# The first 128 columns of w_in on ScalarE's DMA queue, and dummy products around TensorE's first transposes

### Which function is being tuned?

```python
def _mixer(x, pool_prev, conv_prev, start_pos, w_in, w_pool_map, pool_scale, conv_w, w_out):
    h = jnp.einsum('btd,de->bte', x, w_in)        # 1024 -> 2048 columns
    v, gate_b, gate_c, xc = ...                   # four parts of 512 columns
    # v: trailing means over windows 2/4/8/16, minus v, one 128x128 map per window, scaled
    # u = gate_c * xc; causal convolution of width 3; times gate_b
    y = jnp.einsum('bte,ed->btd', jnp.concatenate([pool_out, conv_out], axis=-1), w_out)
    return y, new_pool, new_conv

def _layer(x, ...):
    m, new_pool, new_conv = _mixer(x, ...)
    x = _layer_norm(DEEPNORM_ALPHA * x + m, ln1_g, ln1_b)
    # top-1 of 4 expert groups, then top-2 of its 8 experts, SwiGLU with 1024 -> 512 -> 1024
    f = _hier_moe(x, ...)
    return _layer_norm(DEEPNORM_ALPHA * x + f, ln2_g, ln2_b), new_pool, new_conv
```

### What was edited?

Chunk 0 of `w_in` is no longer loaded by SyncE after three of the tokens' tiles. ScalarE issues it as its first instruction, on its own queue, while SyncE issues the five tiles one after another. TensorE multiplies the identity by itself (128x128, f32, into a bank that is not read): 8 times before the first transposes, 6 times after the third tile's, and 8 times more once chunk 0 has landed. The helper for such products moves up and takes the bank as an argument; its earlier callers keep bank 2.

```diff
@@ block.sync
-            for j in range(3):
-                load_x(j)
-            load_values(0)
-            for j in range(3, NT):
+            for j in range(NT):
                 load_x(j)
             for c in range(1, NG):
                 load_values(c)
@@ block.tensor
             pe.wait_ge(consts_made, 1)
+
+            def keep_warm(products, bank=2):
+                for _ in range(products):
+                    pe.matmul(ps[:, bank, 0:P], ident[:, :], ident[:, :], start=True, stop=True)
...
+            keep_warm(8, 7)
             for j in range(3):
                 turn_x(j)
+            keep_warm(6, 7)
+            pe.wait_ge(value_loaded[0], 16)
+            keep_warm(8, 7)
...
-            def keep_warm(products):
-
-                for _ in range(products):
-                    pe.matmul(ps[:, 2, 0:P], ident[:, :], ident[:, :], start=True, stop=True)
@@ block.scalar
+            act.dma_start(win_a[:, :, 0:P], w_in.rearrange("(p k) c -> p k c", k=KD)[:, :, 0:P]).then_inc(value_loaded[0], 16)
```

### What did one profiled run look like?

The page is one execution under the profiler, slowest core; times in us unless marked ns, Lnnn a source line. Parts: engine busy times, 40 slices in busy tenths (PEclk is TensorE's granted clock), DMA queues, the critical chain, the costliest instruction groups (busy, mean ns, idle before and its releaser), DMA issues.

```text
span 696.4 us, 10578 instructions
## 1 busy us (share of the span) xinstructions
PE 598.3 (86%) x4194; PEld 413.3 (59%) x4194; DVE 307.1 (44%) x785; ACT 217.7 (31%) x316; POOL 160.0 (23%) x187
## 2 busy tenths in 40 slices
PE   5999999999999999999999777777788677768783
PEld 5999999977886555555555344444444444445351
DVE  3454286615567415354535243333333433333544
ACT  3242313401122314534453242414323232424040
POOL 1000000000000323344243323332222232233333
PEclk8899999999999999999999999999999999999998
DMA  9990330746199999999999999999999999999991
GB/s 248 259 336 18 135 121 1 300 186 271 61 360 423 329 415 417 416 417 419 421 417 414 416 417 420 421 420 422 421 420 420 419 419 418 421 418 418 420 405 64
DMA packets 45786, 236.07 MB, mean 339 GB/s; under 512 B 13700, under 2 KB 18308, under 8 KB 28888
## 3 DMA queue, kind: packets, MB, share of 16 engines
q1 hardware_dynamic: 32191, 220.92, 78.8%
q0 software_dynamic: 12688, 11.78, 5.1%
q10 hardware_dynamic: 857, 2.67, 1.0%
HBM read 238.22 MB, written 30.20 MB: 385 GB/s over the span
## 4 chain that ended last, share of the span: by engine, by line
PE 43%; DMA 33%; SPq 16%; DVE 5%; issue 1%; ACT 1%; POOL 0%; POOLq 0%; DVEq 0%; ACTq 0%
DMA blocks<-in_w 24%; PE ps L548 14%; PE ps L723 11%; SPq L401 10%; PE ps L605 7%; DMA eleventh_block<-in_w 7%; PE ps L744 6%; SPq L405 4%; DMA blocks<-in_w_in 1%; PE ps L634 1%; PE ps L709 1%; PE ps L732 1%; PE ps L618 1%; SPq L425 1%; DVE blocks L1283 1%
## 5 line engine op out<-in xcount | busy, mean ns | idle before, releaser
L723 PE MATMUL ps<-blocks,ln 128*64 128x256 f32 x1952 | 224.8, 383 | 45.6 <-DMA blocks<-in_w 44.1
L723 PEld LDWEIGHTS ps<-blocks,ln 128*64 128x64 f32 x1952 | 151.6, 138 | 120.2 <-issue 67.9
L744 PE MATMUL ps<-blocks,hT 128*64 128x512 f32 x480 | 111.0, 604 | 22.1 <-DMA blocks<-in_w 21.3
L744 PEld LDWEIGHTS ps<-blocks,hT 128*64 128x64 f32 x480 | 32.8, 138 | 82.0 <-issue 52.8
L1018 ACT ACTIVATE std<-rstd,eps 128x1 f32<-128x1 f32 x32 | 9.4, 294 | 211.6 <-DVEq L1570 211.5
L1538 DVE SCALAR_TENSOR_TENSOR h_rows<-silu,slot_gate,ps 128x256 f32<-128x256 f32 x33 | 15.8, 480 | 97.2 <-PE ps L723 97.0
L1126 POOL DMA_INDIRECT out<-prev,final_row x32 | 32.1, 1002 | 86.8 <-DVE prev L1576 85.9
L1122 POOL DMA_INDIRECT prev<-first_outputs,final_row x32 | 34.0, 1062 | 77.6 <-DMA first_outputs<-ye,first_row 46.7
L548 PE MATMUL ps<-xT_high,w_in_high 128*128 128x288 f32 x256 | 42.3, 309 | 4.7 <-ACT w_in_high L827 3.5
L968 ACT ACT_TABLE_LOAD x30 | 38.5, 1283 | 20.8 <-PE ps L723 20.4
L1549 DVE TENSOR_TENSOR ye<-ye,ps 128x512 f32<-128x512 f32 x16 | 11.0, 688 | 71.8 <-PE ps L744 71.8
(11 more groups left out here) (242 smaller groups left out, 765.6 us busy)
## 6 DMA issues: line engine op xcount, KB each, us to landing
blocks<-in_w SPq DMA_DIRECT2D x86, 2048.0 KB, 43.2
eleventh_block<-in_w SPq DMA_DIRECT2D x8, 2048.0 KB, 44.8
blocks<-in_w_in SPq DMA_DIRECT2D x3, 2048.0 KB, 10.0
blocks<-in_w_out SPq DMA_DIRECT2D x2, 2048.0 KB, 7.8
blocks<-in_w SPq DMA_DIRECT2D x4, 1024.0 KB, 37.6
x_tok<-in_x_prompt SPq DMA_DIRECT2D x4, 512.0 KB, 5.4
blocks<-in_w_in SPq DMA_DIRECT2D x4, 512.0 KB, 11.9
first_outputs<-in_x_prompt SPq DMA_DIRECT2D x4, 512.0 KB, 8.3
```

Of the source, the lines that this page charges most:

```text
L723: mm = pe.matmul(ps[64 * g:64 * g + 64, bank, 0:FH], x, w[:, k, g * FH:(g + 1) * FH], start=(k == 0), stop=(k == KD - 1))
L744: mm = pe.matmul(ps[64 * g:64 * g + 64, BY, :], hT[:, k % 2, k // 2 * SLOTS:(k // 2 + 1) * SLOTS], w[:, k, g * DH:(g + 1) * DH], start=(k ...
```

### What were the times without the change?

| | |
|---|---|
| time, median of 3 | 695.56 us |
| profiled execution: its time, its span | 698.17 us, 696.4 us |
| PE busy, share of the span | 598.3 us, 86% |
| granted TensorE clock, mean | 0.982 |
| PE from 60 to 160 us | busy for 100.00 us, clock 1.00 |
| DMA from 160 to 690 us | busy share 0.96, 392 GB/s |
| load of a tile of 128 tokens, issue to landing, median of 4 | 5.4 us |
| load of the tile of 64 tokens, issued at 3.78 us | lands 11.3 us later |
| load of a 128-column chunk of w_in, median of 4 | 11.9 us |

### What did the forecast say?

The first 28 us were taken as bound by chunk 0's landing, its rounded copy and the projection. Savings of 0.4 + 2.8 + 0.8 = 4.0 us took 695.6 to 691.6 us, range 688.6 to 694.8.

### Did it help?

Run time went up by 0.76%.

The changed kernel takes 700.87 us (median of 4, 698.27 to 701.77) against 694.39 us before (median of 4): a ratio of 1.0076 [1.0039, 1.0114]; the brackets hold the 95% interval. Run again beside other kernels it gave 700.12 us against 693.76 us, a ratio of 1.0096 [1.0066, 1.0127]. The forecast was 691.6 us.

What follows compares the result with a forecast made beforehand.

Steps and rivals of the forecast that it cites:

- Chunk 0 should land by about 10 us: Start of the kernel: chunk 0, issued some 1.5 us earlier beside the tokens, lands by about 10 us instead of 11.85 us.
- the first half: First half of the projection with chunk 0, 24 products: forecast to start at about 12.6 us, 0.4 us earlier, at 2.4 GHz.
- They may slip by half a microsecond: The 24 token transposes, 4.75 us ending at 9.5 us, may end half a microsecond later through sharing the DMA engines.
- The 14 dummies behind them add 2.8 us: TensorE after the 24 transposes: 14 dummy products add 2.8 us, so the first half starts at about 12.6 us.
- At 2.4 GHz it saves the 2.8 us: First half of the projection: at 2.4 GHz it saves its surplus of 2.8 us over 3.3 us for the same products.
- 2.8 and 1.7: Surplus microseconds of the projection's first and second halves at the low clock; all of 2.8 and half of 1.7 counted saved.
- The gain should be carried to the end: After the start: full-clock TensorE work up to the routing releases the expert weights, so the 4.0 us gain reaches the end.
- The way to the other side: At the start: tiles and chunk 0 no earlier, eight dummies push the first half back 0.6 us, clock falls anyway: 696.5 us.

### Why was the prediction wrong?

**The main cause.** The chunk of 128 columns that the first products need (chunk 0) lands later on the second queue. It was issued 1.4 us earlier than before, yet it landed at 13.97 us (and at 14.2 and 13.9 us in two further traces with the same loads), where two traces of the kernel before have 11.83 and 10.11 us, and two of kernels that differ from it only by dummy products or by 8 KB on ScalarE's queue 11.78 and 11.11 us. With the load moved and no dummy products at all the kernel took 698.40 us against 693.76 us, a ratio of 1.0068 [1.0041, 1.0095]; by the medians that is most of the change's 1.0096. The dummies (products of the identity with itself that nobody reads) with the loads as before took 694.83 us, 1.0019 [0.9996, 1.0042].

**"Chunk 0 should land by about 10 us."** This is the step that failed first: it landed at 13.9 to 14.2 us, and the first half started at 16.07 us and not at 12.6 us. An earlier issue was taken for an earlier landing. On SyncE's queue the chunk stands in line: behind three tiles, ahead of two tiles and of three more chunks. On ScalarE's queue it stands beside all of them. Between 4 and 8 us the second queue had 34.3% of the engines' time and SyncE's 63.9%, and the last 22 packets of the chunk still moved between 12 and 14 us. The Trainium skill says under "DMA: Bandwidth & Descriptors", section "Queues, rings and completion order", that each DMA engine takes turns between the queues for which it has work, and that the two issuing engines share the same sixteen. By that rule, the traces agree: both queues move in the same stretch, a tile takes 7.2 us to land instead of 5.4, and chunk 0 takes 13.2 us instead of 9.6. Two runs show the two sides of it. With chunk 0 behind all five tiles on SyncE's queue, and nothing on ScalarE's, it landed at 12.5 us and the kernel was slower, a ratio of 1.0041 [1.0018, 1.0064]. With chunk 0 in its old place and 0.5 MB on ScalarE's queue that no product waited for, the tiles were late instead and the ratio was 1.0035 [1.0014, 1.0056]. The same 0.5 MB put in line on SyncE's queue gave 0.9997 [0.9979, 1.0016], and 8 KB on ScalarE's queue 0.9990 [0.9970, 1.0010].

**"They may slip by half a microsecond."** The slip of the first 24 transposes of tokens through sharing was mis-sized. With the move alone they ended at 11.4 us instead of 9.51 us, 1.9 us later. In the changed kernel they ended at 10.66 us, 1.1 us later, with two waits for tiles in between. Their start at 5.29 instead of 4.76 us is the dummies' doing, not the sharing's: the eight first ones ran until then, and with the move alone the transposes began at 4.88 us.

**"The 14 dummies behind them add 2.8 us."** They were priced like transposes, at 0.2 us each, and cost more: six took 1.50 us and eight took 2.05 us at 2.4 GHz, 3.55 us in all. The six fell into the wait for chunk 0 and cost nothing there. The eight stood on the path, though the rounded copy of the chunk (1.06 us) would have taken part of that time anyway: the first half started 2.10 us behind the landing, where it had started 1.13 us behind it.

**"At 2.4 GHz it saves the 2.8 us."** The mechanism was right in the changed kernel: its first half took 3.16 us. But the saving was measured against one trace of the kernel before that wasn't typical. That execution took 698.17 us where the median was 695.56 us, and its first half, 6.13 us, ran at 1.2 GHz throughout and its second, 4.99 us, for the most part. A second trace of the same kernel has 4.97 and 3.46 us. What there is to save is then some 1.5 us (4.97 us against the 3.43 us that the first half took at full clock in a run of that kernel with 8 KB more to load), not 2.8 and 1.7, and in an execution like that run's, whose clock stayed up without any dummies, it is nothing. The eight dummies start the first half about 1.0 us later than it would start without them, so even a clock that stayed up left little over. Nor is it sure to stay up: with the dummies and the old loads the traced first half took 4.23 us. The Trainium skill says under "TensorE: Matmul & The Clock Gate", section "What's actually happening", that the number of products at the low clock differs between runs of one kernel; the two traces agree, with 6.13 and 4.97 us for the same 24 products.

**"The gain should be carried to the end."** Right in the traces, with the sign turned. The load of the eleventh block of expert weights is issued 184.7 to 186.2 us behind the start of the next chunk, and from that issue to the end every traced kernel needs 482 to 485 us, since the weights set the pace there: in all eleven traces they stream at 418 or 419 GB/s from 250 to 650 us. Ordered by the start of the next chunk:

| kernel | first half starts | next chunk starts | eleventh block's load | span |
|---|---|---|---|---|
| before, with 8 KB on ScalarE's queue | 12.24 | 23.26 | 208.40 | 690.9 |
| before, copy of chunk 0 on SyncE's queue | 11.16 | 23.66 | 208.32 | 692.2 |
| before, second trace | 11.24 | 23.80 | 208.63 | 690.8 |
| move alone, SyncE's other loads held back until chunk 0 had landed | 13.33 | 24.35 | 209.47 | 691.6 |
| before, copy of chunk 0 on ScalarE's queue | 13.24 | 25.70 | 210.88 | 693.4 |
| dummies alone | 14.38 | 26.20 | 212.03 | 696.6 |
| chunk 0 behind the five tiles on SyncE's queue | 13.66 | 26.24 | 212.34 | 695.8 |
| changed, second trace | 16.29 | 27.06 | 213.19 | 695.7 |
| move alone | 15.01 | 27.45 | 212.60 | 694.9 |
| before, first trace | 12.96 | 28.19 | 213.29 | 696.4 |
| changed, first trace | 16.07 | 28.34 | 214.50 | 696.5 |

The windows from 250 to 650 us, of the second trace of the kernel before and below it of the changed kernel's second trace, show that nothing is different there (the last two columns are the DMA share and GB/s):

```profile
250.00:650.00 400.00, 333.89 (x2392) 192.08 (x2388) 155.33 (x449) 143.01 (x194) 128.21 (x123) 0.99 1.01 419
```
```profile
250.00:650.00 400.00, 331.19 (x2411) 192.15 (x2408) 151.93 (x435) 143.03 (x194) 129.89 (x125) 1.00 1.01 419
```

The two second traces differ by 3.3 us at the next chunk (27.06 - 23.80), 4.6 us at the eleventh block (213.19 - 208.63) and 4.9 us at the end (695.7 - 690.8), of the 6.4 us between the medians (700.12 - 693.76).

**The way to the other side** was named in the prediction, and it came true in part. Tiles and chunk were not merely no earlier but later, chunk 0 by 2 to 4 us; the dummies' push was 1.0 us (1.4 us with the old loads) and not 0.6 us; and the clock, which was to fall all the same, stayed up in the first half of both traces of the changed kernel and fell in the second half of one. It was given 696.5 us and little weight, where the changed kernel took 700.9 us.

**What stays open.** The traced executions of the kernels that load chunk 0 on ScalarE's queue are the shortest of their runs: 698.27 us of a median of 700.87, 697.48 of 700.12, 696.64 of 698.40, and 693.45 of 696.60 with the other loads held back. So some 1.8 to 3.2 us of their time is seen in no trace. In the changed kernel the clock goes with it: the two traced executions have a mean granted clock of 0.987 and 0.992, the other eight 0.976 to 0.984. With the move alone it does not: all eight executions have 0.985 to 0.992, and the traced one, the shortest, the lowest. Whether it is a still later landing at the start or something behind it wasn't shown; holding SyncE's other loads back won about half of the move's loss back (1.0036 [1.0016, 1.0056] instead of 1.0068 [1.0041, 1.0095]), not all of it. How often the clock falls in spite of the dummies wasn't shown either: one trace was taken of the dummies alone, of an execution 3.5 us above its median. And no run changed the size of the packets, so how much of the delay is due to pieces of 512 bytes and how much to the second queue as such stays open.

### What carries over to other kernels?

In these runs a second DMA queue was no second set of engines: what is moved to it leaves its place in line and shares with everything that is in flight. If a transfer is wanted before others, put it ahead of them on one queue; use the second only if the first has nothing urgent. And before a saving is read from one trace, compare that execution's own time with the median: here the stretch to be repaired was mostly one long execution's bad luck.

### What did the runs show of the hardware?

- The clock can fall after TensorE is busy again. With the dummies and the old loads it was idle from about 10 to 11.82 us and worked without a break from there, at a clock of 1.00 up to 13 us; from 14 to 16 us the clock was 0.50, and the first half took 4.23 us instead of some 3.4. Dummies behind a wait did not prevent it there.
- Packets of 512 bytes are dear to whoever shares the engines with them: 0.30 MB of them took 34.3% of the engines' time between 4 and 8 us, 0.98 MB of the tiles 63.9%, nearly twice the time for a byte (114 against 65 percentage points for 1 MB). Packets overlap, so this is a rough measure.
- The start of one and the same program varied by 4.4 us between two executions, by the landing of one transfer (10.11 or 11.83 us) and by the clock.
- A granted clock of 1.00 in the column isn't proof of full speed ahead of the first fall that a trace records. The windows from 14 to 15 us, of the run with a copy of chunk 0 on ScalarE's queue and below it of the kernel before, have the same six products, at 1.00 and at 0.50:

```profile
14.00:15.00 1.00, 1.00 (x6) 1.00 (x5) 0.44 (x1) 0.00 (x0) 0.00 (x0) 1.00 1.12 156
14.00:15.00 1.00, 1.00 (x6) 1.00 (x5) 0.16 (x1) 0.00 (x0) 0.00 (x0) 0.50 1.19 287
```

  In the same way eight dummies took 3.78 us at 1.72 us and 2.05 us at 14.01 us of the changed kernel's trace, both at 1.00, and the first 24 transposes took 4.75 us in the kernel before and 3.37 us behind eight dummies. The count of products in a microsecond shows the clock more surely there.
